# Gated linear attention, sample part: the gate halves of value chunks 0 and 7 are copied by VectorE into float32 tiles in SBUF, and their products move from slots 4 and 6 to slots 1 and 3

## The chip, the cores and the metric

The kernel runs on all 8 cores of one Trainium2 chip. Each core computes its own share (two prompt sequences and one sample), nothing is exchanged, and the time is that of the slowest core, in microseconds on the device. Every time below is from the slowest core of one profiled execution unless the text says otherwise.

## The reference: what is computed

One layer of a hybrid backbone: a half-step feed-forward block, a token mixer (four heads of gated linear attention, GLA, and sixteen SSD heads), a second half-step feed-forward block, and a final norm. The change lies in the GLA heads. For one head, with the keys and queries of width 128 and values of width 256:

```python
q, k, v, r, af, ab, z, xbc, dtf, dtb = jnp.split(h @ lw['w_in'], split_idx, axis=-1)
g = jnp.cumsum(log_a, axis=2)                   # log_a = log_sigmoid(lr @ w_a2 + b_a) / 16
q_i = q * jnp.exp(g - g_ref);  k_i = k * jnp.exp(g_ref - g)
scores = jnp.where(causal, einsum(q_i, k_i), 0.0)
o_intra = einsum(scores, v);  chunk_kv = einsum(k_state, v)
state = state * dec_c[..., None] + kv_c         # over the chunks, forward and backward
o_inter = einsum(q * jnp.exp(g), prev)
o = _rmsnorm(o_f + flip(o_b), lw['gla_norm_w']) * jax.nn.silu(r)
```

`v` is the value, `r` the gate of the same 256 columns. The kernel computes both with one product of a chunk's 128 tokens: 512 columns, `v` on the left, `r` on the right.

## The kernel before, in words

Each core holds 1536 tokens: 512 of two prompt sequences (mixer part `w = 0`) and 1024 of one sample (`w = 1`, `is2d`), both in chunks of 128. Activations stay in SBUF in transposed form (`xT`, `hT`), weights come in blocks through four slots in SBUF that GpSimd loads. Every engine has its own program, written out by hand in one order; `at(name, key)` is a semaphore value to wait for, `inc` raises it. PSUM has eight banks. `begin(kind, ...)` takes a bank and waits until what was in it has been read: the table `banks` says which signal frees which kind (`"vr": "rs"` means that the bank of a value product is free when ScalarE has written `rs`). The front of a head takes banks 3 to 7 in turn (`begin_front`), so a product waits for the reader of the product five places ahead of it.

A GLA head of the sample is done in 14 slots (`NS`). In slot `s` each engine first does the back of head `h - 1` (`gla_back`), then the front of head `h` (`gla_front`). Chunks go in the order 0, 7, 1, 6, 2, 5, 3, 4. The tables of the constructor say what falls in which slot:

- `gate_s`: gate products (TensorE, L723), then ScalarE exp and ln (L1120, L1122), then VectorE `lh`, `ll` (L1467, L1469).
- `qk_s`: `q` and `k` projections (L573 by way of `acc`), copied by ScalarE one slot later (`qT`, `kT`, L1126).
- `d1_s`: the cumulated log gates (eight 128x128 products), two exponentials on ScalarE (`Eq`, `Ek`, L1133, L1134), and on VectorE the block that makes `qi` and `ki` (L1480 to L1487).
- `vr_s`: the product of value and gate of a chunk, eight 128x512 products (L746 by way of L573). One slot later VectorE copies the left half (`vtok`, L1472).
- `rs_s`: ScalarE's Silu of the right half, straight from PSUM (L1137). Silu and Exp lie in different tables of ScalarE, so ScalarE loads a table before the first Silu of a head and before the first Exp of the next.
- `kt_s`: transposes of `ki` (L752) and score products `cF`, `cB` (L757), copied by VectorE as `kit` and `comb` (L1501 to L1508).
- `chain_s`: the chunk products `kv` of the head before (L771), VectorE's state update `Sg` (L1534), ScalarE's scaled copy of the state `Sgst` (L1152).
- `po_s`: the head's output products `po`, ScalarE's sums of squares (L1158 to L1163), VectorE's `og` (L1546), and four slots later the transposes `ot` (L799), copied as `oT` (L1167).

GpSimd multiplies the gates `rs` by the norm weight once per head (L1864) and issues the weight loads; SyncE loads the states.

Of the kernel before, what the change touches and what calls it, by code (L numbers as in the profile page):

```python
# [7 lines left out]
F32 = mybir.dt.float32  # L8
# [17 lines left out]
class Signals:  # L26
# [18 lines left out]
    def inc(self, name, *key):  # L45
        return self._up(1, name, key)
# [57 lines left out]
def view(sb, off, nelem, dt):  # L104
    a = sb[:, off // 4:(off + nelem * _esize(dt)) // 4]
    return a if dt == F32 else a.bitcast(dt)
# [25 lines left out]
def program(table):  # L132
# [38 lines left out]
    with contextlib.ExitStack() as es:  # L171
# [3 lines left out]
        at, inc, dma = sig.at, sig.inc, sig.dma  # L175
        banks = Banks(ps, sig, table.get("banks", {}), {
# [97 lines left out]
        class Mix:  # L274


            def __init__(self, w, T0, NT, seqs, v, is2d):
# [35 lines left out]
                if is2d:  # L313
                    self.qT = [hT[:, c4, 0:512] for c4 in range(2)]
                    self.kT = [hT[:, 2 + c4, 0:512] for c4 in range(2)]
                    self.ki = [[c4v(hT[:, 4 + 2 * d + c4, 0:512]) for c4 in range(2)] for d in range(2)]
                    assert MA.off <= 68672 + 2048
                    Sg1 = view(sb, MA.base + 68672 + 2048, 512, F32)
                    self.Sg = [[[a[:, 256 * d:256 * d + 256] for a in (cst[:, 640:1152], Sg1)] for d in range(2)]]
                else:  # L320
                    self.qT, self.kT = [MA.take(512, BF16)], [MA.take(512, BF16)]
                    self.ki = [[c4v(MA.take(512, BF16))] for _ in range(2)]
                    self.Sg = [[[MA.take(256, F32)] for _ in range(2)] for _ in seqs]
# [69 lines left out]
                if is2d:  # L393
                    self.NS = 14
                    self.gate_s = {0: [(0, 0)], 1: [(1, 0)], 2: [(0, 1)], 3: [(1, 1)]}
                    self.qk_s = {0: [("q", 0)], 1: [("k", 0)], 2: [("q", 1)], 3: [("k", 1)]}
                    self.d1_s = {2: [(0, 0)], 3: [(1, 0)], 4: [(0, 1)], 5: [(1, 1)]}
                    self.vr_s = {4: [0], 6: [7], 7: [1], 8: [6], 9: [2], 10: [5], 11: [3], 12: [4]}
                    self.rs_s = {7: [0, 7], 8: [1], 9: [6], 10: [2], 11: [5], 12: [3], 13: [4]}
                    self.kt_s = {8: [0], 9: [1]}  # L400
                    self.chain_s = {0: [0, 1], 1: [2], 2: [3, 4], 3: [5], 4: [6, 7]}
                    self.po_s = {4: [1], 5: [2, 0], 6: [3]}
                    self.po_bank = [2, 0, 1, None]
                    self.ot_bank = [2, 0, 1, 2]
                    self.xc_s = {s: [divmod(s, 2)] for s in range(12)}
                else:
                    self.NS = 9
                    self.gate_s = {0: [(0, 0), (1, 0)]}
                    self.qk_s = {0: [("q", 0)], 1: [("k", 0)]}
                    self.d1_s = {2: [(0, 0), (1, 0)]}  # L410
                    self.vr_s = {2: [0], 3: [1], 4: [2], 5: [3]}
                    self.rs_s = {5: [0, 1], 6: [2], 7: [3]}
                    self.kt_s = {6: [0]}
                    self.chain_s = {0: [0], 1: [1]}
                    self.po_s = {3: [0], 4: [1]}
                    self.po_bank = [2, 0]
                    self.ot_bank = [1, 2]
                    self.xc_s = {s: [(s, 0)] for s in range(6)}
# [54 lines left out]
            def first(self, d, c):  # L473

                return any(init == "zero" and c == (cs[0] if d == 0 else cs[-1]) for cs, init, _ in self.seqs)

            def gstate(self, si, d, i):
                return self.Sg[si][d][i % len(self.Sg[si][d])]
# [84 lines left out]
        def pe_prog(e):  # L563
# [150 lines left out]
            def begin_front(kind, *key):  # L714
                return begin(kind, *key, bank=3 + banks.next(5))

            def gla_front(M, h, s):
# [23 lines left out]
                for c in M.vr_s.get(s, ()):  # L741
                    sB = slots.of(("B", w, h), 8, 512)
                    if c == 0:
                        e.wait_ge(*slots.landed(("B", w, h)))
                    bk = begin_front("vr", w, h, c)
                    acc(bk, [(hT[:, k, M.chunk(c)], sB[:, k, :]) for k in range(8)]).then_inc(*inc("f_vr", w, h, c))  # L746
                for c4 in M.kt_s.get(s, ()):
                    for d in range(2):
# [316 lines left out]
        def act_prog(e):  # L1065
# [46 lines left out]
            def gla_front(M, h, s):  # L1112
# [21 lines left out]
                    e.activation(M.T_Ek[n % 2], bk3, AF.Exp, scale=1.0 / 16).then_inc(*inc("Ek", w, h, d, c4))  # L1134
                for c in M.rs_s.get(s, ()):
                    e.wait_ge(*at("vtok", w, h, c))
                    e.activation(M.rs[b][:, c, :], banks.of("vr", w, h, c)[:, 256:512], AF.Silu).then_inc(*inc("rs", w, h, c))  # L1137

            def gla_back(M, h, s):
                w, b = M.w, h % 2  # L1140
# [207 lines left out]
        def dve_prog(e):  # L1348
# [109 lines left out]
            def gla_front(M, h, s):  # L1458
# [10 lines left out]
                    e.tensor_tensor(ll, lf, lh, ALU.subtract).then_inc(*inc("ll", w, h, d, c4))  # L1469
                for c in M.vr_s.get(s - 1, ()):  # L1470
                    e.wait_ge(*at("f_vr", w, h, c))
                    e.tensor_copy(M.vtok[b][:, c, :], banks.of("vr", w, h, c)[:, 0:256]).then_inc(*inc("vtok", w, h, c))  # L1472
                for d, c4 in M.d1_s.get(s - 1, ()):
                    n = 2 * c4 + d
                    Eq, Ek, cs = M.T_Eq[n % 2], M.T_Ek[n % 2], slice(c4 * 4, c4 * 4 + 4)
# [594 lines left out]
```

## Time and profile before

| | us |
|---|---|
| median of 3 runs | 1487.61 (1487.42 to 1487.76) |
| the profiled execution's own time | 1488.83 |
| its span on the slowest core (core 7) | 1487.2 |
| TensorE busy | 1327.9 (89%) |
| ScalarE busy | 626.4 (42%) |
| VectorE busy | 603.4 (41%) |
| GpSimd busy | 131.6 (9%) |
| fronts of sample heads 1, 2 and 3, start to start | 43.59, 42.35, 43.47 |

The busy shares are means over stages with different limits. TensorE works nearly without a pause in the feed-forward parts (from 72 to 430 us, and from 1141 us on); in the mixer it waits for VectorE and ScalarE at places that the rows below name. In the timeline rows the number in brackets is how long the engine stood idle ahead of the row, and what ended it.

### The profile page before, as it was taken

What the parts mean: (1) busy time and instruction counts of PE and PEld (TensorE: products, weight loads), DVE (VectorE), ACT (ScalarE), POOL (GpSimd) and SP (SyncE); (2) the same over time, 40 slices, a digit from 0 to 9 for tenths busy, and PEclk for the clock granted to TensorE, in tenths of its full rate; (3) what the DMA queues carried; (4) which work ended last, traced back from release to release, by engine and by line L of the source; (5) the groups of instructions that cost most, each with busy time, mean ns of one, the idle gap of its engine ahead of it and who ended that gap; (6) DMA issues with size and microseconds to landing.
All of it is one profiled execution on the core that took longest, in us unless ns stands there. A gap on an engine that the chain in (4) does not pass through costs nothing.

```text
span 1487.2 us, 25256 instructions; the slowest of 8 cores (1476.9 to 1487.2 us)
## 1 busy us (share of the span) xinstructions
PE 1327.9 (89%) x8780; PEld 680.2 (46%) x8780; DVE 603.4 (41%) x1134; ACT 626.4 (42%) x1470; POOL 131.6 (9%) x158
## 2 busy tenths in 40 slices
PE   1399999999989888779888899898799999999998
PEld 1144444444434445444444445554554444444445
DVE  2032221111247736556666443855865222211124
ACT  2362111100367637725677516866758211110014
POOL 1000000000001112201011102204000000000000
PEclk8599999999999999989899899999999999999999
DMA  7836447555154673221222232110104333212213
GB/s 157 168 95 113 86 86 142 102 99 95 32 89 80 125 137 71 62 48 32 51 50 51 58 72 72 30 30 1 30 2 85 58 57 57 48 27 51 41 48 142
DMA packets 24451, 107.11 MB, mean 72 GB/s; under 512 B 2663, under 2 KB 6152, under 8 KB 16136
## 3 DMA queue, kind: packets, MB, share of 16 engines
q0 software_dynamic: 13664, 85.24, 31.6%
q1 hardware_dynamic: 10664, 20.25, 3.9%
q8 instruction: 75, 1.23, 0.3%
q14 instruction: 48, 0.39, 0.1%
HBM read 180.23 MB, written 10.49 MB: 128 GB/s over the span
## 4 chain that ended last, share of the span: by engine, by line
PE 71%; ACT 9%; issue 7%; DVE 6%; DMA 4%; POOL 2%; DVEq 0%; ACTq 0%; SPq 0%; POOLq 0%
PE PS L573 34%; PE PS L606 29%; ACT SB L1215 3%; DMA SB<-ffn_w_in 2%; PE PS L827 2%; POOL SB L1845 2%; DVE SB L1678 1%; DMA SB<-consts 1%; PE PS L591 1%; DMA SB<-w_mod 1%; PE PS L661 1%; DVE SB L1373 1%; DMA SB<-xin 1%; ACT SB L1074 1%; ACT L1120 1%
## 5 line engine op out<-in xcount | busy, mean ns | idle before, releaser
L573 PE MATMUL PS<-SB 128*128 128x512 bf16 (+5 forms) x3770 | 627.2, 321 | 49.7 <-DMA SB<-w_mod 22.9
L606 PE MATMUL PS<-SB 128*128 128x512 bf16 x2112 | 463.8, 382 | 14.9 <-DMA SB<-ffn_w_in 10.6
L573 PEld LDWEIGHTS PS<-SB 128*128 128x128 bf16 x3770 | 301.5, 99 | 346.7 <-issue 79.9
L606 PEld LDWEIGHTS PS<-SB 128*128 128x128 bf16 x2112 | 207.3, 98 | 266.5 <-issue 23.2
L1386 DVE TENSOR_TENSOR SB<-SB,PS 128x512 bf16<-128x512 f32 x132 | 89.9, 687 | 366.1 <-PE PS L606 337.5
L1110 ACT ACTIVATE SB<-PS 128x512 f32<-128x512 f32 x132 | 77.8, 597 | 336.2 <-PE PS L606 336.2
L1379 DVE SCALAR_TENSOR_TENSOR SB<-PS,SB 128x512 f32<-128x512 f32 x95 | 71.0, 750 | 201.6 <-PE PS L573 201.4
L1215 ACT ACTIVATE SB<-PS,SB 128x128 f32<-128x128 f32 x384 | 108.0, 380 | 15.9 <-DVE SB L1678 8.4
L1678 DVE TENSOR_TENSOR SB<-SB 128x512 bf16<-128x512 f32 x96 | 71.0, 742 | 28.0 <-ACT SB L1215 28.0
L1074 ACT ACTIVATE SB<-SB 128x512 bf16<-128x512 f32 x72 | 39.4, 616 | 95.8 <-DVE SB L1379 83.4
L1085 ACT ACTIVATE SB<-SB 128x512 bf16<-128x512 f32 x72 | 51.7, 801 | 33.3 <-DVE SB L1359 24.8
L1845 POOL TENSOR_TENSOR SB<-SB 128x512 bf16<-128x512 bf16 x44 | 54.0, 1255 | 95.3 <-DVE SB L1601 62.5
L1373 DVE TENSOR_TENSOR SB<-SB 128x512 f32<-128x512 f32 x72 | 45.8, 687 | 28.0 <-ACT SB L1080 27.7
L1321 ACT ACTIVATE SB<-PS 128x512 bf16<-128x512 f32 x24 | 14.3, 596 | 99.1 <-PE PS L661 99.1
L895 PE MATMUL PS<-SB 128*128 128x128 bf16 x384 | 54.3, 222 | 0.0
L897 PE MATMUL PS<-SB 128*128 128x128 bf16 x384 | 54.3, 222 | 0.0
L1817 POOL DMA_DIRECT2D SB<-ffn_w_in x22 | 11.7, 533 | 388.5 <-PE PS L606 267.7
L897 PEld LDWEIGHTS PS<-SB 128*128 128x128 bf16 x384 | 38.1, 99 | 12.0 <-issue 1.1
L1864 POOL TENSOR_TENSOR SB<-SB 128x1024 bf16<-128x1024 bf16 x12 | 25.5, 2134 | 202.4 <-ACT SB L1137 202.4
L955 PE MATMUL PS<-SB 128*128 128x64 bf16 x384 | 27.3, 194 | 16.6 <-DVE SB L1678 16.0
L892 PE MATMUL PS<-SB 128*128 128x512 bf16 x96 | 37.3, 388 | 3.7 <-ACT SB L1215 3.3
L1152 ACT ACTIVATE SB<-SB 128x256 bf16<-128x256 f32 x80 | 35.2, 499 | 11.3 <-DVE SB L1534 10.5
(170 smaller groups left out, 1105.0 us busy)
## 6 DMA issues: line engine op xcount, KB each, us to landing
SB<-ffn_w_in POOLq DMA_DIRECT2D x22, 1024.0 KB, 9.0
SB<-w_mod POOLq DMA_DIRECT2D x18, 1024.0 KB, 12.4
SB<-ffn_w_out POOLq DMA_DIRECT2D x16, 704.0 KB, 7.1
SB<-w_b POOLq DMA_DIRECT2D x8, 1024.0 KB, 9.2
SB<-w_out POOLq DMA_DIRECT2D x8, 1024.0 KB, 9.2
SB<-xin SPq DMA_DIRECT2D x6, 1024.0 KB, 8.1
y<-SB SPq DMA_DIRECT2D x12, 512.0 KB, 2.7
SB<-w_a POOLq DMA_DIRECT2D x8, 512.0 KB, 6.8
```

What stands on the lines that cost most here:

```text
L573: ins = e.matmul(out, lhsT, rhs, start=(i == 0), stop=(i == last))
L606: ins = e.matmul(bk, sv[:, k, c0:c0 + 128], hT[:, k, t * 512:(t + 1) * 512], start=(k == 0), stop=(k == 7))
L895: e.matmul(o_, M.dtah[:, c, c0 + h4:c0 + h4 + 1].to_broadcast([128, 128]), TRIb[d], start=False, stop=False)
L897: ins = e.matmul(o_, M.dtal[:, c, c0 + h4:c0 + h4 + 1].to_broadcast([128, 128]), TRIb[d], start=False, stop=(h4 == 3))
L1074: e.activation(sq[:, k], xT[:, k, t * 512:(t + 1) * 512], AF.Square).then_inc(*inc("sq", i, t, k))
L1110: e.activation(tmp[n % 3], banks.of("g", i, b, jj, t), AF.Silu).then_inc(*inc("sgt", i, b, jj, t))
L1215: ins = e.activation(M.T_eL[ui % 2][:, h4, :], banks.of("bb", w, g, u)[:, h4 * 128:(h4 + 1) * 128], AF.Exp, bias=M.SM[:, d, 0, c, hh:hh + 1])
L1373: e.tensor_tensor(tmp_of(i, n), xT[:, k, t * 512:(t + 1) * 512], rstd_of(i, t), ALU.mult) \
L1379: e.scalar_tensor_tensor(xs, banks.of("o", *key), gatT[:, i, m, v:v + 1], xs, ALU.mult, ALU.add) \
L1386: e.tensor_tensor(actT[:, 2 * b + jj, t * 512:(t + 1) * 512], tmp[n % 3], banks.of("u", i, b, jj, t), ALU.mult).then_inc(*inc("actT", i, b ...
L1678: e.tensor_tensor(M.T_scr[ui % 2], M.T_eL[ui % 2], M.CB[:, c, :].unsqueeze(1).to_broadcast([128, 4, 128]), ALU.mult).then_inc(*inc("scr", ...
L1845: e.tensor_tensor(v3(M.T_xw[si][d]), v3(M.x_tok[:, c, :]), bc3(M.SM[:, d, 2, c, :]), ALU.mult) \
```

## The change

The sample part's value products of chunks 0 and 7 are issued in slots 1 and 3 (before: 4 and 6), those of chunks 1, 6 and 2 one slot earlier each (6, 7, 8 for 7, 8, 9). For chunks 0 and 7 VectorE copies the right half too, right behind `vtok`, into a float32 tile `kept` in SBUF, and the bank is free from that copy (`rc`) on. Their Silu stays in slot 7 and reads `kept`; the Silus of chunks 1, 6 and 2 go one slot earlier. The prompt part keeps its tables.

```diff
@@ banks
-            "row": "bcT", "af": "afT", "dtp": "dt_raw", "q": "qT", "k": "kT", "kt": "kit", "vr": "rs",
+            "row": "bcT", "af": "afT", "dtp": "dt_raw", "q": "qT", "k": "kT", "kt": "kit", "vr": "rs", "vk": "rc",
@@ Mix.__init__
+                    self.kept = {c: view(sb, MA.base + 68672 + 1024 * n, 256, F32) for n, c in enumerate((0, 7))}
...
-                    self.vr_s = {4: [0], 6: [7], 7: [1], 8: [6], 9: [2], 10: [5], 11: [3], 12: [4]}
-                    self.rs_s = {7: [0, 7], 8: [1], 9: [6], 10: [2], 11: [5], 12: [3], 13: [4]}
+                    self.vr_s = {1: [0], 3: [7], 6: [1], 7: [6], 8: [2], 10: [5], 11: [3], 12: [4]}
+                    self.rs_s = {7: [0, 7, 1], 8: [6], 9: [2], 10: [5], 12: [3], 13: [4]}
@@ Mix
+            def value_kind(self, c):
+                return "vk" if c in self.kept else "vr"
@@ pe_prog, gla_front
-                    bk = begin_front("vr", w, h, c)
+                    bk = begin_front(M.value_kind(c), w, h, c)
@@ act_prog, gla_front
+                    if c in M.kept:
+                        e.wait_ge(*at("rc", w, h, c))
-                    e.activation(M.rs[b][:, c, :], banks.of("vr", w, h, c)[:, 256:512], AF.Silu).then_inc(*inc("rs", w, h, c))
+                    e.activation(M.rs[b][:, c, :], M.kept[c] if c in M.kept else banks.of("vr", w, h, c)[:, 256:512], AF.Silu) \
+                        .then_inc(*inc("rs", w, h, c))
@@ dve_prog, gla_front
-                    e.tensor_copy(M.vtok[b][:, c, :], banks.of("vr", w, h, c)[:, 0:256]).then_inc(*inc("vtok", w, h, c))
+                    vr = banks.of(M.value_kind(c), w, h, c)
+                    e.tensor_copy(M.vtok[b][:, c, :], vr[:, 0:256]).then_inc(*inc("vtok", w, h, c))
+                    if c in M.kept:
+                        if h > 0:
+                            e.wait_ge(*at("rs", w, h - 1, c))
+                        e.tensor_copy(M.kept[c], vr[:, 256:512]).then_inc(*inc("rc", w, h, c))
```

The line numbers of the changed kernel are higher: its L578 is L573 of before, L728 is L723, L757 is L752, L762 is L757, L776 is L771, L804 is L799; on VectorE L1475 and L1477 are L1467 and L1469, L1481 is L1472 (`vtok`), L1493 to L1500 are L1480 to L1487, L1547 is L1534; L1485 is the new copy.

First place, TensorE, slots 2 and 3 of a sample head's front (head 2 of before, from the chunk product `kv` that opens slot 3: `kv`, gate product of the second half, `k` of the second half, cumulated gates `d1`). Before:

```order
L771 MATMUL PS<-SB 128x256 [waits s_vtok,s_Sg]
L771 MATMUL PS<-SB 128x256
L723 MATMUL PS<-SB 128x128 [waits s_gate_e]
L723 MATMUL PS<-SB 128x128 x3
L573 MATMUL PS<-SB 128x512 [waits s_kT]
L573 MATMUL PS<-SB 128x512 x7
L573 MATMUL PS<-SB 128x128 [waits s_ll,s_gate_e]
L573 MATMUL PS<-SB 128x128 x7
```

Now, at the same place:

```order
L776 MATMUL PS<-SB 128x256 [waits s_vtok,s_Sg]
L776 MATMUL PS<-SB 128x256
L728 MATMUL PS<-SB 128x128 [waits s_kT]
L728 MATMUL PS<-SB 128x128 x3
L578 MATMUL PS<-SB 128x512 [waits s_rc]
L578 MATMUL PS<-SB 128x512 x7
L578 MATMUL PS<-SB 128x128 [waits s_ll,s_gate_e]
L578 MATMUL PS<-SB 128x128 x7
L578 MATMUL PS<-SB 128x512 [waits s_qT]
L578 MATMUL PS<-SB 128x512 x7
```

The last two rows are the value product of chunk 7, which stood in slot 6. Because the value product of chunk 0 has taken a bank in slot 1, the gate product now waits for the copy of the first `k` (`kT`) in place of `gate_e`, and the second `k` for the new copy `rc`.

Second place, TensorE, slots 7 and 8 (the last value product of slot 7, the transposes `ot` of the head before, and slot 8 with its value product, the transposes of `ki` and the score products). Before:

```order
L573 MATMUL PS<-SB 128x512 [waits s_Ek]
L573 MATMUL PS<-SB 128x512 x7
L799 MATMUL PS<-SB 128x128 [waits s_og]
L799 MATMUL PS<-SB 128x128 x3
L573 MATMUL PS<-SB 128x512 [waits s_rs]
L573 MATMUL PS<-SB 128x512 x7
L752 MATMUL PS<-SB 128x128 [waits s_ki,s_Ek]
L752 MATMUL PS<-SB 128x128 x3
L752 MATMUL PS<-SB 128x128 [waits s_ki,s_og]
L752 MATMUL PS<-SB 128x128 x3
L757 MATMUL PS<-SB 128x128 [waits s_rs]
L757 MATMUL PS<-SB 128x128 x3
```

Now:

```order
L578 MATMUL PS<-SB 128x512 [waits s_rc]
L578 MATMUL PS<-SB 128x512 x7
L804 MATMUL PS<-SB 128x128 [waits s_og]
L804 MATMUL PS<-SB 128x128 x3
L578 MATMUL PS<-SB 128x512 [waits s_Ek]
L578 MATMUL PS<-SB 128x512 x7
L757 MATMUL PS<-SB 128x128 [waits s_ki,s_Ek]
L757 MATMUL PS<-SB 128x128 x3
L757 MATMUL PS<-SB 128x128 [waits s_ki,s_og]
L757 MATMUL PS<-SB 128x128 x3
L762 MATMUL PS<-SB 128x128 [waits s_rs]
L762 MATMUL PS<-SB 128x128 x3
```

The value product of slot 8 was chunk 6 and waited for a Silu (`rs`); it is chunk 2 now and waits for an exponential (`Ek`). The transposes and score products behind it wait for the same names as before.

Third place, VectorE, slots 2 to 4 of the same front (after the four state updates of slot 2). Before:

```order
L1467 CAST SB<-SB 128x512 [waits s_lf]
L1469 TENSOR_TENSOR SB<-SB 128x512 [waits s_lh]
L1534 SCALAR_TENSOR_TENSOR SB<-SB,PS 128x256 [waits s_f_kv,s_Sg,s_Sgst] x2
L1467 CAST SB<-SB 128x512 [waits s_lf,s_f_d1]
L1469 TENSOR_TENSOR SB<-SB 128x512 [waits s_lh]
L1480 COPY SB<-SB 128x8 [waits s_qT,s_kT,s_Eq]
L1481 TENSOR_TENSOR SB<-SB 128x512
L1483 TENSOR_TENSOR SB<-SB 128x512 [waits s_Ek]
L1485 COPY SB<-SB 128x4 [waits s_qi0]
L1487 COPY SB<-SB 128x4 [waits s_ki0]
L1534 SCALAR_TENSOR_TENSOR SB<-SB,PS 128x256 [waits s_f_kv,s_Sg,s_Sgst] x2
```

Now, from the same instruction on:

```order
L1477 TENSOR_TENSOR SB<-SB 128x512 [waits s_lh]
L1481 CAST SB<-PS 128x256 [waits s_f_vr]
L1485 COPY SB<-PS 128x256 [waits s_rs]
L1547 SCALAR_TENSOR_TENSOR SB<-SB,PS 128x256 [waits s_f_kv,s_Sg,s_Sgst] x2
...
L1498 COPY SB<-SB 128x4 [waits s_qi0]
L1500 COPY SB<-SB 128x4 [waits s_ki0]
L1547 SCALAR_TENSOR_TENSOR SB<-SB,PS 128x256 [waits s_f_kv,s_Sg,s_Sgst] x2
L1481 CAST SB<-PS 128x256 [waits s_f_vr]
L1485 COPY SB<-PS 128x256 [waits s_rs]
L1493 COPY SB<-SB 128x8 [waits s_qT,s_kT,s_Eq]
```

The pair `vtok`, `rc` of chunk 0 stands between `ll` and the state update of slot 3, that of chunk 7 between the state update of slot 4 and the `qi`, `ki` block of that slot.

## Rows read from the trace of the kernel before

**Rows 1.** The page, chain that ended last: shares by engine
```profile
PE 71%; ACT 9%; issue 7%; DVE 6%; DMA 4%; POOL 2%; DVEq 0%; ACTq 0%; SPq 0%; POOLq 0%
```

**Rows 2.** Stretches, sample heads 1, 2, 3: length; busy PE, PEld, DVE, ACT, POOL; clock; DMA
```profile
702.27:745.86 43.59, 36.57 (x232) 19.89 (x231) 27.57 (x69) 29.49 (x74) 5.31 (x5) 0.88 0.21 44
745.86:788.21 42.35, 35.33 (x232) 18.95 (x231) 27.37 (x69) 29.49 (x74) 5.31 (x5) 0.92 0.22 45
788.21:831.68 43.47, 36.46 (x244) 20.07 (x244) 27.84 (x69) 29.49 (x75) 5.57 (x5) 0.88 0.22 43
```

**Rows 3.** Timeline, TensorE, front of head 2: start, length, line, count [idle before, releaser]
```profile
748.56 1.90 PE L573 MATMUL PS<-SB 128*128 128x512 bf16 x8
750.29 0.38 PE L771 MATMUL PS<-SB 128*128 128x256 bf16 x2
752.97 0.38 PE L771 MATMUL PS<-SB 128*128 128x256 bf16 x2 [2.29 <-DVE SB L1534]
...
753.61 3.89 PE L573 MATMUL PS<-SB 128*128 128x512 bf16 x16
...
760.28 0.38 PE L771 MATMUL PS<-SB 128*128 128x256 bf16 x2
...
770.60 0.38 PE L799 MATMUL PS<-SB 128*128 128x128 bf16 x4 [0.64 <-DVE SB L1546]
774.75 3.53 PE L573 MATMUL PS<-SB 128*128 128x512 bf16 x8 [3.77 <-ACT SB L1137]
```

**Rows 4.** Timeline, ScalarE, same stretch
```profile
756.54 0.58 ACT L1126 ACTIVATE SB<-PS 128x512 bf16<-128x512 f32 x1
...
763.23 0.91 ACT L1152 ACTIVATE SB<-SB 128x256 bf16<-128x256 f32 x2 [1.34 <-DVE SB L1534]
...
770.51 0.60 ACT L1133 ACTIVATE SB<-PS 128x512 f32<-128x512 f32 x1
...
772.93 1.28 ACT L1137 ACT_TABLE_LOAD   x1
774.22 0.38 ACT L1137 ACTIVATE SB<-PS 128x256 bf16<-128x256 f32 x1
```

**Rows 5.** Timeline, VectorE, same stretch
```profile
757.27 0.69 DVE L1469 TENSOR_TENSOR SB<-SB 128x512 bf16<-128x512 f32 x1
...
762.65 0.87 DVE L1534 SCALAR_TENSOR_TENSOR SB<-SB,PS 128x256 f32<-128x256 f32 x2
...
771.21 0.17 DVE L1480 COPY SB<-SB 128x8 f32<-128x8 f32 x1 [0.86 <-ACT SB L1133]
...
774.97 0.87 DVE L1546 SCALAR_TENSOR_TENSOR SB<-PS,SB 128x256 bf16<-128x256 f32 x2
```

**Rows 6.** Stretches of TensorE: length, busy, granted clock, DMA share, GB/s
```profile
442.00:444.00 2.00, 2.00 (x6) 0.50 0.65 135
680.00:682.00 2.00, 0.95 (x13) 1.00 0.34 70
754.40:757.29 2.89, 2.89 (x14) 0.50 1.06 221
774.84:778.11 3.27, 3.27 (x8) 0.50 0.00 0
```

**Rows 7.** Instructions by line: duration in ns, min/median/max, and forms
```profile
L1472 DVE CAST SB<-PS x48: 410/424/426, 450.4 to 831.2; 128x256 bf16<-128x256 f32 x48
L1752 DVE COPY SB<-PS x2: 241/332/424, 17.4 to 17.8; 128x256 f32<-128x256 f32 x1, 128x80 f32<-128x80 f32 x1
```

**Rows 8.** Timeline, TensorE, front of head 0 of the sample
```profile
681.98 10.18 PE L573 MATMUL PS<-SB 128*128 128x512 bf16 x64 [0.76 <-ACT SB L1126]
...
696.56 3.61 PE L573 MATMUL PS<-SB 128*128 128x512 bf16 x16 [0.26 <-ACT SB L1137]
```

**Rows 9.** Load of the first value block: GpSimd's timeline, and the page's DMA issues (last number: us to landing)
```profile
658.26 0.53 POOL L1817 DMA_DIRECT2D SB<-w_b  x1 [40.80 <-PE PS L573]
SB<-w_b POOLq DMA_DIRECT2D x8, 1024.0 KB, 9.2
```

More of the change, by code:

```diff
@@ L320, in __init__ @@
                 else:
+                    self.kept = {}
                     self.qT, self.kT = [MA.take(512, BF16)], [MA.take(512, BF16)]
```

## The prediction

> **What bounds the kernel now.** I read four views, in this order. The chain that ended last comes first: TensorE holds 71% of it, and ScalarE and VectorE together 15% [rows 1]. So the end is set by TensorE's work and by the places where TensorE waits for the other two. Second, the stretches of the three fronts of the sample that run beside a back (heads 1 to 3): each lasts 42.35 to 43.59 us, of which TensorE is busy 35.3 to 36.6 and ScalarE and VectorE under 30 [rows 2]. No engine is full; the order sets the length. Third, the timeline of TensorE in head 2 shows where it waits: 2.29 us in slot 2 for a state update, 0.64 us for the first `og`, and 3.77 us in slot 8, where the value product of chunk 6 wants the bank of chunk 0's, which the Silu frees [rows 3]. Together these are 6.7 us; heads 1 and 3 show the same three waits within 0.02 us. The Silu is late because ScalarE works without a pause from 764 us on and only then loads its table (772.93, 1.28 us) and does the first Silu at 774.22 [rows 4]. Fourth, the clock: after both long waits TensorE runs at 1.2 GHz for about 3 us (0.50 of full speed) [rows 6]. The slot 8 product shows it, 3.53 us long, where the same eight products at full speed take 1.73 (the next row starts that much after 748.56) [rows 3].
>
> Per product of 512 columns that is 0.216 us, per 128 columns 0.054. I walk through head 2 with these, in the clock time of the trace.
>
> **Slots 1 and 2.** The product of chunk 0 (1.73 us) starts at 750.29 and ends at 752.02; the state update was waited for until 752.97 anyway [rows 3]. Cost nothing: it lies wholly in the 2.29 us; without that cover it would be 1.73 us. The wait shrinks to about 0.75 us, so I expect no low clock behind it: the 16 products that took 3.89 us [rows 3] take 1.73 + 0.43. The next chunk product `kv` (before at 757.29) is then done at 756.0.
>
> **Slot 3, two new waits.** The gate product wants `kT`: 756.54 + 0.58 = 757.1 [rows 4], an idle 1.1 us. The second `k` wants the copy `rc`. VectorE ends `ll` so that its next can start at 757.87 (0.60 after 757.27 [rows 5]); then come `vtok` and `rc`. The copy from PSUM of this size took 0.42 us, the cast as well [rows 7]; two in a row start 0.34 apart. So `rc` ends at 758.63 and `k` starts at 758.7. Behind it stand `k`, `d1` and the product of chunk 7, 1.73 + 0.43 + 1.73 = 3.9 us, and only then the chunk product of slot 4: 762.6, where it was 760.28 [rows 3]. VectorE's state update that needs it ran at 762.65 [rows 5]; now it starts at 763.05. That is the price of slot 3: **+0.4 us**, since the 2.3 us of TensorE are hidden by VectorE's own work but for this rest. ScalarE waited 1.34 us for just this update [rows 4], so it is 0.4 later too, and it has no further idle time up to the table load, so all behind it moves by 0.4.
>
> The pair of copies for chunk 7 (0.76 us) follows that update on VectorE and ends at 764.7. The block behind them wants `Eq`, which ScalarE ends at 765.5 (two scaled copies, 0.91, a copy, 0.58, and an exponential, 0.60 [rows 4], overlapping by 0.1 each). So this pair costs nothing; without that cover, 0.76. Reading 256 float32 from SBUF in the Silu costs ScalarE about 0.45 (two such copies in 0.91 [rows 4]) against 0.38; there are two, ahead of a Silu that waits for VectorE, so nothing.
>
> For the copy I weigh a rule. The row says 0.42 us for each half, 0.84 for both [rows 7]. The Trainium skill, "VectorE: DVE Perf Modes", section "Rules for kernel authors", says to work on a matmul's output in PSUM as it is, and to copy it to SBUF only when many operations follow. Here one Silu follows, so by that rule the eight copies are spent for nothing, at 0.34 each 2.7 us if they all lay on the path; by the walk above one per head does.
>
> **Slots 4 to 7.** TensorE has from 762.6 the three `po` groups and `d1` pairs, held once by the state update (764.1), then the products of chunks 1 and 6 (3.5 us), and is through at 769.9. The transposes `ot` start when `og` is there, 770.60 before [rows 3], 771.0 now. One product more than before is done by then; that is the gain.
>
> **Slot 8, what is late next.** The product of chunk 2 needs only an exponential and runs to 773.0. The first transposes of `ki` follow (their bank wants the last `Ek`, 770.51 + 0.49 + 0.59 + 0.4 = 772.0 [rows 4]). The second transposes want the bank of the last `po`, thus the last `og`. Before, that ran at 774.97 for 0.87 us [rows 5], behind a block that waited 0.86 us for ScalarE at 771.21 [rows 5], so it too moves by 0.4: 776.25, and TensorE goes on at 776.4. The Silu wait of 3.77 us becomes an `og` wait of about **3.1 us**, but 1.73 us more work lies ahead of it. Behind it: the score products wait until 777.2 for the Silu of chunk 6, the next transposes until 778.1 for that of chunk 2, and the product of chunk 5 until 779.3 for `comb` (VectorE's four copies after 776.85, some 2.4 us). Then three products (5.2), two chunk products (0.55): the next head starts at 785.1 in place of 788.21 [rows 2], **3.1 us earlier** at full clock.
>
> **The clock behind that wait.** 3.1 us lies between 2.29 and 3.77, and both were followed by about 3 us at 1.2 GHz [rows 6]. I take it that the low level comes again. It meets 24 products of 128 columns (1.3 us at full speed, doubled), 0.3 of it under the waits just named: +1.0. So head 2 gains 2.1 and lasts 40.25 us. Heads 1 and 3 last 1.2 and 1.1 us longer now, at a mean clock of 0.88 against 0.92 [rows 2]; with the long wait turned into work all three should be alike, so they gain 3.3 and 3.2.
>
> **Head 0** has no back; its waits are small (0.76 and 0.26 [rows 8]). The product of chunk 7 ends there at 687.3 only, VectorE stands at its copy, and the `ki` blocks shift by up to 2 us; the same walk sets the product of chunk 5 at 696.8 in place of 696.56 [rows 8]: **+0.25**. The value block is needed three slots earlier; its load is issued at 658.26 and takes some 9.2 us [rows 9], and slot 1 comes at 677, so no wait.
>
> **Sum**: -3.3 - 2.1 - 3.2 + 0.25 = -8.35. The profiled execution took 1488.83 (span 1487.2, so 1.6 around it), that is 1480.5; the median of before lies 1.2 lower at 1487.61, so I predict **1479.3**.
>
> **Bounds of what the trace doesn't show.** Low clock nowhere: each head gains 1.0 more, -11.35, 1476.3. Low clock in slot 3 too: see the first rival.
>
> **Rival 1: the clock falls in slot 3.** Three waits (0.75, 1.1, 1.1 us) fall within 6.5 us, close to half of it idle. For it: both long waits brought the low level. Against it: at 680 us TensorE was busy 0.95 of 2.00 us and kept full speed [rows 6]. If it falls, `k` and `d1` take 3 us at half speed, 1.5 us per head, passed on one for one through the state update and ScalarE: -8.35 + 4.5 = -3.85, 1483.8. The Trainium skill, "TensorE: Matmul & The Clock Gate", section "A second HAM failure mode: psum-queue depth-cycling", tells of a kernel whose many short waits between groups, as it went round the banks, made the clock swing; that speaks for this rival.
>
> **Rival 2: no change.** As rival 1, and the low level after the `og` wait lasts as in heads 1 and 3 now (1.2 us more in each head), while head 0 loses 0.4: -3.85 + 3.6 + 0.15 = -0.1, 1487.5.
>
> **Rival 3: slower, by the low clock in slot 3 alone.** At 442 us TensorE, fully busy, still ran at 0.50 [rows 6]. If the low level covers `k`, `d1` and the product of chunk 7 whole, the 3.9 us become 7.8 and the shift of the state update 0.4 + 3.9. It decides from 2.1 us of added shift (2.5 in all) on, where the head's gain is gone; at 3.9 each head loses 1.8 us: 5.4 + 0.25, 1493.3.
>
> **Chances.** The forecast 0.50, rival 1 0.25, rival 2 0.15, rival 3 0.10. 0.2% (3 us) is about what can be told from no change, so faster 0.75, same 0.15, slower 0.10. The range takes the forecast with its full-clock end, rival 1, and most of the way to rival 2: 1475.5 to 1487.0. The likeliest case alone: 1476.3 to 1481.5.
>
> **What would show it.** In TensorE's timeline of heads 1 to 3: no wait for L1137 in slot 8; waits of about 1.1 us for L1126 and for the new copy in slot 3; about 3 us for L1546 ahead of the second transposes; fronts of about 40 us. Wrong would be: a wait of more than 2 us in slot 3; the state update of slot 4 more than 1 us later against the head's start; low clock between slots 3 and 5; head 0 longer by over 1 us; or a wait for L1137 that stays.

## The result: 1484.62 us, 0.2% faster, less than half of what was forecast

The changed kernel takes 1484.62 us (median of 15 runs); before it took 1487.79 in the same session (15 runs). The ratio is 0.9979, with a 95% interval of 0.9972 to 0.9987: a gain of 3.2 us where 8.35 were forecast. The profiled execution took 1484.62 us; its slowest core is core 4, with a span of 1483.1. In some executions one die is in a slower state, with a lower clock; the ratios are taken without these, the medians over all executions, so the two can differ by 0.1%.

Page of the changed kernel, busy time of each engine:

```profile
PE 1323.0 (89%) x8780; PEld 679.6 (46%) x8780; DVE 604.6 (41%) x1142; ACT 626.0 (42%) x1470; POOL 131.8 (9%) x158
```

The shares hardly differ from before. Stretches of the changed kernel on core 4, fronts of heads 0 to 3 (columns as in [rows 2]), and then the front of head 2 on core 6:

```profile
672.44:702.13 29.69, 27.21 (x184) 14.11 (x181) 20.20 (x52) 15.74 (x31) 1.47 (x2) 1.00 0.20 37
702.13:744.87 42.74, 35.29 (x231) 19.88 (x231) 27.84 (x71) 29.14 (x74) 5.31 (x5) 0.92 0.22 44
744.87:785.69 40.82, 33.70 (x231) 19.22 (x230) 27.66 (x71) 29.07 (x74) 5.30 (x5) 0.96 0.22 46
785.69:827.08 41.39, 34.00 (x244) 19.73 (x244) 28.06 (x72) 29.29 (x75) 5.66 (x5) 0.96 0.23 46
```

```profile
744.00:783.25 39.25, 31.90 (x227) 18.08 (x231) 27.65 (x71) 29.05 (x74) 5.31 (x5) 1.00 0.24 48
```

Against [rows 2] heads 1, 2 and 3 are 0.85, 1.53 and 2.17 us shorter (head 3 to the same end as there, 826.99), and head 0 is 0.68 longer than its 29.01 of before. That is -3.9 on the slowest cores; over all eight cores the mean of the four fronts together fell from 157.73 to 154.61, -3.1. That this equals the measured gain of 3.2 is in part chance. Behind the fronts (from the end of head 3's to the end of the span) the cores take 656.0 us in the mean, 0.9 more than before (655.1), and the slowest core of before reached its first front 0.8 us later (673.26 against 672.44). The reader is to see the seventh number, the granted clock, next to the length: 42.74 at 0.92, 40.82 at 0.96, 39.25 at 1.00, for the same instructions. In these fronts each 0.04 less is one stretch of some 3.3 us at 1.2 GHz (half the speed: 3.3/2 of 41 is 0.04). On seven cores the fronts look as on core 4; core 6 has no such stretch in head 2, but two in head 3 (43.12 us at 0.92).

Timeline of TensorE, changed kernel, core 4: slot 3 of head 1, then slots 2 to 8 of head 2:

```profile
715.40 5.73 PE L578 MATMUL PS<-SB 128*128 128x512 bf16 x24 [1.13 <-DVE SB L1485]
...
751.99 0.38 PE L776 MATMUL PS<-SB 128*128 128x256 bf16 x2 [0.57 <-DVE SB L1547]
...
752.62 2.35 PE L578 MATMUL PS<-SB 128*128 128x512 bf16 x16
...
756.28 0.38 PE L728 MATMUL PS<-SB 17*128 17x128 bf16 x4 [1.10 <-ACT SB L1131]
757.79 4.06 PE L578 MATMUL PS<-SB 128*128 128x512 bf16 x24 [1.13 <-DVE SB L1485]
761.69 0.38 PE L776 MATMUL PS<-SB 128*128 128x256 bf16 x2
...
770.26 0.38 PE L804 MATMUL PS<-SB 128*128 128x128 bf16 x4 [0.91 <-DVE SB L1559]
...
775.65 0.38 PE L757 MATMUL PS<-SB 128*128 128x128 bf16 x4 [3.05 <-DVE SB L1559]
...
776.46 0.38 PE L762 MATMUL PS<-SB 128*128 128x128 bf16 x4 [0.20 <-ACT SB L1144]
...
777.22 1.00 PE L757 MATMUL PS<-SB 128*128 128x128 bf16 x8
...
779.29 6.03 PE L578 MATMUL PS<-SB 128*128 128x512 bf16 x24
```

The 3.77 us for the Silu of [rows 3] are gone; in their place stand 3.05 us for `og` (L1559), and in slot 3 the two waits of 1.10 and 1.13 us. Slot 3 lasts 4.06 us in head 2 and 5.73 in head 1, behind the same wait. Three stretches at the low level, in head 1 (slot 3, then behind slot 8's wait) and in head 2 (behind slot 8's wait), columns as in [rows 6]:

```profile
715.90:719.10 3.20, 3.20 (x14) 0.50 0.03 5
736.50:739.60 3.10, 3.10 (x25) 0.50 0.02 5
777.40:780.60 3.20, 3.20 (x24) 0.50 0.02 5
```

Timeline of VectorE, changed kernel, head 2:

```profile
756.90 0.42 DVE L1481 CAST SB<-PS 128x256 bf16<-128x256 f32 x1
757.23 0.41 DVE L1485 COPY SB<-PS 128x256 f32<-128x256 f32 x1
...
762.31 0.87 DVE L1547 SCALAR_TENSOR_TENSOR SB<-SB,PS 128x256 f32<-128x256 f32 x2 [1.20 <-PE PS L776]
```

### The profile page after: what moved, and what is told of

The parts are those of the page before. It is cut to its first block, busy times and chain, and to the rows that moved or that the text cites. A ratio compares the mean times of both kernels' runs of the same rounds, so it can differ in the third digit from the quotient of the medians.

```text
span 1483.1 us, 25278 instructions; the slowest of 8 cores (1474.6 to 1483.1 us)
## 1 busy us (share of the span) xinstructions
PE 1323.0 (89%) x8780; PEld 679.6 (46%) x8780; DVE 604.6 (41%) x1142; ACT 626.0 (42%) x1470; POOL 131.8 (9%) x158
## 4 chain that ended last, share of the span: by engine, by line
PE 71%; ACT 9%; DVE 7%; issue 7%; DMA 4%; POOL 2%; DVEq 0%; ACTq 0%; SPq 0%; POOLq 0%
PE PS L578 34%; PE PS L611 30%; ACT SB L1223 3%; DMA SB<-ffn_w_in 2%; PE PS L832 2%; POOL SB L1858 2%; DVE SB L1691 1%; DMA SB<-consts 1%; PE PS L596 1%; DMA SB<-w_mod 1%; PE PS L666 1%; DVE SB L1381 1%; ACT SB L1079 1%; DMA SB<-xin 1%; ACT SB L1160 1%
## 5 line engine op out<-in xcount | busy, mean ns | idle before, releaser
L578 PE MATMUL PS<-SB 128*128 128x512 bf16 (+5 forms) x3770 | 620.4, 319 | 42.6 <-DMA SB<-w_mod 23.9
L578 PEld LDWEIGHTS PS<-SB 128*128 128x128 bf16 x3770 | 301.2, 99 | 334.7 <-issue 64.0
```

Of the source, the lines that this page charges most:

```text
L578: ins = e.matmul(out, lhsT, rhs, start=(i == 0), stop=(i == last))
```

## The experiments

A table of the timed results first (4 to 15 executions each). The kernel before was run beside each, with medians of 1487.14 to 1487.94, and each ratio is to those. "Fronts" are heads 0 to 3 summed, "behind" is the time from there to the end of the span, both means over the cores of the profiled execution; "clock" is that of heads 1, 2, 3 on most cores.

| kernel | us | ratio to before (95%) | fronts | behind | clock |
|---|---|---|---|---|---|
| before | 1487.79 | | 157.7 | 655.1 | .88 .92 .88 |
| changed | 1484.62 | 0.9979 (0.9972 to 0.9987) | 154.6 | 656.0 | .92 .96 .96 |
| 1 copies only | 1487.67 | 1.0002 (0.9992 to 1.0012) | 156.6 | 656.7 | .96 .96 .88 |
| 2 chunk 0 only | 1488.81 | 1.0011 (1.0001 to 1.0021) | 158.9 | 655.4 | varies |
| 3 changed, product repeated in slot 8 | 1486.83 | 0.9998 (0.9987 to 1.0008) | 154.5 | 656.8 | .96 .96 .92 |
| 4 copies ahead of `lh`, `ll` | 1478.24 | 0.9941 (0.9928 to 0.9954) | 148.3 | 655.7 | .96 1.0 .96 |
| 5 chunk 5 in slot 8 | 1481.50 | 0.9955 (0.9942 to 0.9969) | 149.4 | 656.5 | .96 .96 .92 |
| 6 both 4 and 5 | 1471.60 | 0.9893 (0.9879 to 0.9906) | 140.5 | 656.1 | 1.0 1.0 1.0 |
| 7 as 4, product repeated in slot 8 | 1476.57 | 0.9924 (0.9910 to 0.9937) | 145.2 | 657.2 | 1.0 1.0 1.0 |
| 8 before, product repeated in slot 7 | 1481.06 | 0.9955 (0.9942 to 0.9969) | 151.5 | 655.5 | .96 .96 .96 |
| 9 as 8, `k` repeated in slot 1 too | 1480.62 | 0.9955 (0.9940 to 0.9971) | 150.0 | 655.6 | 1.0 1.0 1.0 |
| 10 as 6, `qT`, `kT` ahead on ScalarE | 1473.22 | 0.9912 (0.9897 to 0.9926) | 143.6 | 655.7 | .96 1.0 1.0 |

No edit changes an instruction of the part behind the fronts, and yet its length differs: it too has short stretches at the low level, at places that change from kernel to kernel. Granted clock of TensorE from 1025 to 1065 us on core 0, experiment 4, then experiment 7 (columns as in [rows 6]); behind the fronts this core takes 655.8 us in the first and 657.5 in the second:

```profile
1025.00:1065.00 40.00, 29.08 (x390) 1.00 0.12 25
```

```profile
1025.00:1065.00 40.00, 29.04 (x350) 0.91 0.15 28
```

So up to some 2 us of a difference between two times can arise there, and what an edit does is read from the fronts.

### 1. The copies without the moves

```diff
-                    self.vr_s = {1: [0], 3: [7], 6: [1], 7: [6], 8: [2], 10: [5], 11: [3], 12: [4]}
-                    self.rs_s = {7: [0, 7, 1], 8: [6], 9: [2], 10: [5], 12: [3], 13: [4]}
+                    self.vr_s = {4: [0], 6: [7], 7: [1], 8: [6], 9: [2], 10: [5], 11: [3], 12: [4]}
+                    self.rs_s = {7: [0, 7], 8: [1], 9: [6], 10: [2], 11: [5], 12: [3], 13: [4]}
```

> The copies of the changed kernel without its moves: the products stand in slots 4 and 6 as before, only their banks are freed by VectorE's copy. Theory A (the gain comes from freeing the bank; the long wait of slot 8 goes over to the og of the last po, and the clock falls behind it all the same): in slot 8 no wait for the Silu L1137 ahead of a product, but one of about 3.5 us for og ahead of the second transposes; heads 1 to 3 at 41 to 42.5 us; 1484 to 1486 us, so at least half of the change's gain. Rival B (the gain comes from the products' work done in the idle time of slots 1 and 3): no gain, 1487 to 1489 us.

No gain in time; the fronts are 1.1 us shorter together, less than the part behind them is longer (1.6). Timeline of TensorE, core 5, head 2, the waits of slots 2 and 8:

```profile
750.75 0.38 PE L776 MATMUL PS<-SB 128*128 128x256 bf16 x2 [2.29 <-DVE SB L1547]
...
773.80 0.58 PE L757 MATMUL PS<-SB 128*128 128x128 bf16 x4 [3.38 <-DVE SB L1559]
```

The copies alone take the Silu wait of 3.77 us away, and an `og` wait of 3.38 us stands there at once. Of the 3.1 us by which the change shortens the fronts, at most 1.1 come with the freed bank by itself; the rest came only with the products issued ahead of that wait.

### 2. Chunk 0 moved, chunk 7 not

```diff
-                    self.vr_s = {1: [0], 3: [7], 6: [1], 7: [6], 8: [2], 10: [5], 11: [3], 12: [4]}
-                    self.rs_s = {7: [0, 7, 1], 8: [6], 9: [2], 10: [5], 12: [3], 13: [4]}
+                    self.vr_s = {1: [0], 6: [7], 7: [1], 8: [6], 9: [2], 10: [5], 11: [3], 12: [4]}
+                    self.rs_s = {7: [0, 7], 8: [1], 9: [6], 10: [2], 11: [5], 12: [3], 13: [4]}
```

> Chunk 0's product moves to slot 1, chunk 7's stays in slot 6, both are copied. Theory A: chunk 0 lies in the idle time of slot 2 as in the changed kernel, and slot 3 loses the 1.73 us of chunk 7 that shifted the state update of slot 4, so the og comes about 0.4 us earlier per head, while one product less lies ahead of the og wait; 1483.5 to 1485.5 us, as the changed kernel within 1 us. Rival B (moves make the gain, each its share): half of the gain, 1486 us.

A little slower than before, where both theories had a gain. Timeline of TensorE, core 1: head 0, then head 1, slots 3 and 8:

```profile
692.96 0.38 PE L762 MATMUL PS<-SB 128*128 128x128 bf16 x4 [1.55 <-DVE SB L1485]
...
716.11 3.73 PE L578 MATMUL PS<-SB 128*128 128x512 bf16 x16 [1.13 <-DVE SB L1485]
...
734.14 0.59 PE L757 MATMUL PS<-SB 128*128 128x128 bf16 x4 [3.56 <-DVE SB L1559]
```

All the waits of the change are there (1.13 in slot 3, 3.56 in slot 8), with one product less ahead of slot 8, and head 0 pays 1.5 us or more. Moving chunk 0 alone doesn't pay; chunk 7 alone was not run.

### 3. The changed kernel, with work in slot 8's wait

The product of chunk 2 is issued twice in heads 1 to 3; the values stay the same, 1.73 us of TensorE work are added per head.

```diff
                     bk = begin_front(M.value_kind(c), w, h, c)
+                    if M.is2d and h > 0 and c == 2:
+                        acc(bk, [(hT[:, k, M.chunk(c)], sB[:, k, :]) for k in range(8)])
                     acc(bk, [(hT[:, k, M.chunk(c)], sB[:, k, :]) for k in range(8)]).then_inc(*inc("f_vr", w, h, c))
```

> The changed kernel with the eight matmuls of chunk 2's product issued twice in heads 1 to 3 (the second overwrites the first with the same values): 1.73 us of useless work per head just ahead of the og wait of 3.05 us. Theory A (the low clock behind that wait costs about 1.5 us per head): the wait shrinks to 1.3 us, the clock stays at full speed in slots 8 to 12, heads 2 and 3 last about 39.3 us and head 1 about 41; about 4 to 5 us faster than the changed kernel, 1480 us. Rival C (the wait itself is the cost and the clock plays no part): no change, 1484.6 us. Rival D (more work, longer): 1486 us and more.

Timeline of TensorE, core 3, head 2, slots 3, 8 and behind:

```profile
755.99 5.73 PE L578 MATMUL PS<-SB 128*128 128x512 bf16 x24 [1.13 <-DVE SB L1487]
...
775.50 0.38 PE L759 MATMUL PS<-SB 128*128 128x128 bf16 x4 [1.32 <-DVE SB L1561]
...
778.35 5.34 PE L578 MATMUL PS<-SB 128*128 128x512 bf16 x24
```

Behind slot 8 TensorE now keeps full speed (24 products in 5.34), but slot 3 takes 5.73 us in place of 4.06: the low stretch has moved there, the front stays at 0.96 and gains nothing. Head 1 is 1.5 us shorter than in the changed kernel (one low stretch fewer), head 3 on most cores 1.6 longer (one more), so the fronts together are as long as there (154.5 and 154.6). The 4 to 5 us of Theory A did not come; the time is 2.2 us longer, 0.8 of it behind the fronts. The clock isn't tied to the one long wait.

### 4. VectorE makes `vtok` and `rc` ahead of `lh` and `ll`

```diff
+                for c in M.vr_s.get(s - 1, ()):
+                    e.wait_ge(*at("f_vr", w, h, c))
...
+                        e.tensor_copy(M.kept[c], vr[:, 256:512]).then_inc(*inc("rc", w, h, c))
                 for d, c4 in M.gate_s.get(s, ()):
...
-                for c in M.vr_s.get(s - 1, ()):
...
```

> The changed kernel with VectorE's copies vtok and rc ahead of lh and ll in a slot (they stood behind them), which in slot 2 puts them into VectorE's idle time. Theory A: the second k no longer waits 1.13 us for the copy, the state update of slot 4 comes 0.4 us earlier, and the low clock that head 1 shows in slot 3 may stay away; heads 0.4 to 0.5 us shorter, head 0 up to 1 us, head 1 up to 1.7 more: 1481 to 1483.5 us. Rival E (the waits of slot 3 lie beside other work and cost nothing): no change, 1484.6 us.

Fronts of heads 1 and 2 on core 0, then of head 2 on core 5:

```profile
694.44:734.32 39.88, 33.54 (x231) 19.51 (x231) 28.17 (x71) 29.12 (x74) 5.30 (x5) 0.96 0.24 48
734.32:772.77 38.45, 32.11 (x231) 18.07 (x231) 27.74 (x71) 29.04 (x74) 5.30 (x5) 1.00 0.24 49
```

```profile
743.44:784.17 40.73, 34.56 (x231) 20.13 (x231) 28.08 (x71) 29.07 (x74) 5.31 (x5) 0.92 0.22 46
```

No wait for `rc` is left. At full clock the front shrinks by 0.8 us (39.25 to 38.45), and on most cores heads 1 and 2 have one low stretch less each: the fronts together are 6.3 us shorter than in the changed kernel, and so is the time (6.4; 5.7 by the ratios), more than the 1.1 to 3.6 us expected and nearly twice what the change itself brought. Cores 3 and 5 run head 2 of this same program with a low stretch of twice the length (granted clock 0.51 from 772.3 to 779.1 us on core 5), 2.3 us longer, although every wait of TensorE ahead of it in the head is the same to 0.01 us on cores 0 and 5 (0.57, 1.10, 0.54, 0.90 or 0.91, 3.04 or 3.05).

### 5. Chunk 5's product into slot 8's wait

```diff
-                    self.vr_s = {1: [0], 3: [7], 6: [1], 7: [6], 8: [2], 10: [5], 11: [3], 12: [4]}
-                    self.rs_s = {7: [0, 7, 1], 8: [6], 9: [2], 10: [5], 12: [3], 13: [4]}
+                    self.vr_s = {1: [0], 3: [7], 6: [1], 7: [6], 8: [2, 5], 11: [3], 12: [4]}
+                    self.rs_s = {7: [0, 7, 1], 8: [6, 2], 9: [5], 12: [3], 13: [4]}
```

> The changed kernel with chunk 5's product in slot 8 behind chunk 2's, thus useful work in the wait of 3.05 us for og; its Silu stays one slot behind. Theory A (the new wait of slot 8 is a place where TensorE's work was lacking): the wait shrinks to 1.3 us, the score products then wait about 0.7 us longer for Silus, so about 1 us less per head at full clock, and what the clock gives on top: 1479 to 1482 us. Rival F (everything behind the wait is held by comb and the Silus, not by TensorE): no change, 1484.6 us.

Slot 8 of head 2 on core 0:

```profile
770.42 0.63 PE L757 MATMUL PS<-SB 128*128 128x128 bf16 x8 [1.54 <-DVE SB L1559]
```

The `og` wait falls from 3.05 to 1.54 us, filled with work that the head needs where experiment 3 put repeated work. Heads 1 and 2 last 39.9 and 39.3, both still at 0.96, so a low stretch is left in each, and head 3 has two. Core 1 runs head 1 at full clock, in 38.24 us: 1.0 less than the 39.25 of the changed kernel, as Theory A had it. The time, 1481.5, lies in its range too.

### 6. Both

The edits of 4 and of 5 together; of 5 the line of the products:

```diff
+                    self.vr_s = {1: [0], 3: [7], 6: [1], 7: [6], 8: [2, 5], 11: [3], 12: [4]}
```

> The two edits together: copies ahead of lh and ll on VectorE (e4), and chunk 5's product in slot 8 (e5). Theory A: the gains add, as they lie in different slots: 1474 to 1477 us. Rival: the clock falls at another place of the same head, and no more than e4's time comes out, 1478 us.

Front of head 2 on core 0, and its slot 8 on core 7:

```profile
732.11:769.15 37.04, 32.01 (x227) 17.99 (x230) 27.64 (x71) 29.10 (x74) 5.29 (x5) 1.00 0.24 51
```

```profile
768.28 0.63 PE L757 MATMUL PS<-SB 128*128 128x128 bf16 x8 [1.56 <-DVE SB L1559]
```

Six of eight cores stay at full clock through all three heads (cores 1 and 7 show 0.96 in heads 1 and 3, 1.5 us each). 1471.6 us beats both kernels, 16 us under before, and is 2.4 us better than the expectation, since most low stretches went with the waits. At full clock the front is 2.2 us shorter than that of the changed kernel (37.04 against 39.25), 0.4 more than the 0.8 of experiment 4 and the 1.0 of experiment 5 add up to.

### 7. As 4, with work in slot 8's wait

The edit of 4, and this one of 3:

```diff
+                    if M.is2d and h > 0 and c == 2:
+                        acc(bk, [(hT[:, k, M.chunk(c)], sB[:, k, :]) for k in range(8)])
```

> The kernel e4 (copies ahead on VectorE) with chunk 2's product issued twice in heads 1 to 3, so that in both slots 3 and 8 less than 1.4 us of waiting stands in one piece. Theory G (the low clock follows the share of idle time over a longer stretch than one wait; in e3 the filled wait of slot 8 only moved the low stretch to slot 3): with both places filled it stays away in all three heads, each lasts 38.5 us, 1475 to 1476.5 us. Rival: a low stretch stays in every other head as in e4, 1478 us.

Front of head 2 on core 0:

```profile
739.60:778.14 38.54, 33.68 (x235) 18.86 (x239) 27.75 (x71) 29.07 (x74) 5.31 (x5) 1.00 0.24 49
```

Clock 1.00 in every head on every core. The front is as long as in experiment 4 at full clock (38.45), so what its fronts gain over experiment 4 (3.1 us) is the clock alone, bought with work that computes nothing new. Of this the time shows 1.7 us, as the part behind the fronts is 1.5 us longer. In experiment 3 the same edit moved the low stretch; without the wait for `rc` it removes it.

### 8. The kernel before, with work in its Silu wait

```diff
                     bk = begin_front("vr", w, h, c)
+                    if M.is2d and h > 0 and c == 1:
+                        for _ in range(2):
+                            acc(bk, [(hT[:, k, M.chunk(c)], sB[:, k, :]) for k in range(8)])
```

> The kernel before with chunk 1's product issued three times in heads 1 to 3 (the last has the right values): 3.46 us of useless work in the 3.77 us in which TensorE waits for the Silu. Theory A (about 1.6 us per head of the time before were low clock behind this wait, more in heads 1 and 3): 5 us faster than before, 1482.5 to 1484 us, though nothing useful is done earlier. Rival C (the clock plays no part): no change, 1487.8 us. Rival (the low stretch moves to another place of the head, as in e3): within 1.5 us of before.

Timeline of TensorE, core 3, head 2, slots 2 and 8:

```profile
749.41 0.38 PE L774 MATMUL PS<-SB 128*128 128x256 bf16 x2 [2.30 <-DVE SB L1537]
750.04 4.02 PE L573 MATMUL PS<-SB 128*128 128x512 bf16 x16
...
771.21 1.89 PE L573 MATMUL PS<-SB 128*128 128x512 bf16 x8 [1.12 <-ACT SB L1140]
```

3.5 us of repeated products per head, no other edit, and the kernel is 6.4 us faster than before beside it (1487.46): twice the gain of the change, and somewhat more than Theory A had. The fronts are 6.2 us shorter, so the gain lies there. One low stretch is left, in slot 2 (16 products in 4.02 us, where 2.35 are full speed).

### 9. As 8, slot 2's wait filled too

```diff
-                    acc(bk, [(sA[:, k, c0:c0 + 128], hT[:, k, M.tok(tl)]) for k in range(8)]) \
+                    for _ in range(2 if M.is2d and h > 0 and (kind, tl) == ("k", 0) else 1):
+                        ins = acc(bk, [(sA[:, k, c0:c0 + 128], hT[:, k, M.tok(tl)]) for k in range(8)])
+                    ins \
```

> The kernel e8 (before, with useless repeats of chunk 1's product) with the k product of slot 1 issued twice too, 1.73 us of useless work in the 2.29 us of slot 2. Theory H (a low stretch costs only where TensorE sets the pace: the one in slot 2 of before fell on q and d1, which nobody waited for): the low stretch of slot 2 vanishes, all three heads run at full clock, and their length stays 40.7 us; 1481 us, no change against e8. That makes 40.7 us the full-clock length of the kernel before, against 39.25 of the changed one. Rival: each low stretch costs its 1.6 us, heads of 39.1 us, 1476 us.

Fronts of heads 1 and 2, core 5:

```profile
700.62:740.83 40.21, 37.09 (x256) 20.30 (x255) 27.20 (x69) 29.40 (x74) 5.32 (x5) 1.00 0.24 47
740.83:781.03 40.20, 37.09 (x256) 20.27 (x255) 27.29 (x69) 29.39 (x74) 5.30 (x5) 1.00 0.23 47
```

The old order at full clock lasts 40.2 us. The low stretch of slot 2 had cost only 0.5 us per head (40.7 to 40.2), where Theory H had nothing and its rival 1.6; presumably because VectorE and ScalarE set the pace there, which no run isolates. The one behind the Silu wait cost the rest: 42.35 to 40.7 in head 2. The time is the same within its interval as in experiment 8, though the fronts are 1.5 us shorter.

### 10. As 6, ScalarE copies `qT` and `kT` ahead of the gates' exp and ln

```diff
+                for kind, tl in M.qk_s.get(s - 1, ()):
+                    e.wait_ge(*at("f_" + kind, w, h, tl))
...
                 for d, c4 in M.gate_s.get(s, ()):
...
-                for kind, tl in M.qk_s.get(s - 1, ()):
...
```

> The kernel e6 (copies ahead on VectorE, chunk 5 in slot 8) with ScalarE's copies qT and kT ahead of the gate's exp and ln in a slot. Theory: kT is ready 1.2 us earlier in slot 2, so the 1.1 us that TensorE waits for it in slot 3 goes, while ln and with it lh and ll of the same slot come 0.5 us later; the state update of slot 4 comes up to 0.6 us earlier: 1 to 2 us faster than e6, 1470 us. Rival I (the later lh and ll take it back, as they stand ahead of the state updates on VectorE): no change or up to 1.5 us slower, 1471.5 to 1473 us.

Timeline of TensorE, core 0, head 2, slots 3 to 5:

```profile
750.21 0.38 PE L728 MATMUL PS<-SB 17*128 17x128 bf16 x4 [0.37 <-ACT SB L1122]
...
758.16 6.03 PE L578 MATMUL PS<-SB 128*128 128x256 bf16 x41 [2.21 <-DVE SB L1547]
```

The wait for `kT` shrinks to 0.37, but exp and ln, which VectorE's chain of state updates sits behind, come later, and TensorE waits 2.21 us for a state update. At full clock heads 1 to 3 last 1.0 us longer than in experiment 6 (38.05 and 37.07 in head 2) and head 0 0.6 us less. Most cores also have a low stretch in head 1. The fronts are 3.0 us longer together, the time 1.6 us, with intervals of the ratios that overlap. Rival I had it so.

## Why the prediction missed: the clock term, and head 0

**The waits and the walk at full clock: close.** The Silu wait went, and its place was taken by the waits for `kT`, `rc`, `og` and Silu 6 where the walk had them, each within 0.2 us (1.10, 1.13, 0.91 and 3.05, 0.20 us). The copies took 0.41 to 0.42 us each as forecast. The walk gave 39.24 us for head 2 at full clock; core 6 lasted 39.25. That it is so close is partly luck: by the end of the `og` wait core 6 was 0.2 us behind the walk (30.76 us into the head for 30.54), and the two small waits that the walk had behind it, for the Silu of chunk 2 and for `comb`, were shorter by as much.

**State update of slot 4: 0.25 us more than forecast.** It starts 17.44 us into the head (762.31 - 744.87); before it was 16.79 (762.65 - 745.86), so +0.65 for a forecast +0.4. It follows the start of its chunk product (761.69) by 0.62 us, where the walk had left 0.45; the rest is that product's own 0.1.

**The step that failed: "The clock behind that wait".** I put one low stretch at +1.0 us per head and took heads 1 and 3 to be alike with head 2, at 40.25. Both were wrong. First the size: one low stretch costs 1.57 us (40.82 on core 4 against 39.25 on core 6, same slot 8 wait). My +1.0 counted only the 24 products of 128 columns, as if the low level began with the first of them. It began 1.6 us after the wait had ended (at full speed from 775.65, slow from 777.22 on), cost some 0.9 us there, and went on into the products of 512 columns behind them, which I had priced at full speed: 24 of them took 6.03 us from 779.29 on, where experiment 3 has 5.34, so 0.7 more. Then the number: I took every head to have one low stretch. Head 1 has two on every core (clock 0.92), the other in slot 3 (5.73 in place of 4.06 us), which is what I had as rival 1 and named as a sign of being wrong; it lasts 42.74, 3.5 over the full clock. Against my 40.29, 40.25 and 40.27 the three heads miss by 2.45, 0.57 and 1.03, together 4.05 of the 4.5 us missed on the slowest cores. The remaining 0.43 is head 0.

**What I compared with was wrong too.** I counted the new head's 3.1 us gain against 42.35, a length that held two low stretches. Experiment 9 gives the old order 40.2 at full clock, so the order itself gains 1.0 us per head (40.2 to 39.25), less 0.68 in head 0: some 2.2 us. (The repeated products cost little by themselves: 38.54 us in experiment 7 against 38.45 in experiment 4, at full clock.) The other 1.0 us of the time's gain, 1.7 of the slowest core's, is clock (in heads 1 to 3 one or two low stretches fewer on most cores). The walk had mixed the two: its full-clock gain contained the low clock of before.

**Head 0: +0.68 in place of +0.25.** TensorE, changed kernel, core 4, head 0 (before: [rows 8]):

```profile
682.67 10.13 PE L578 MATMUL PS<-SB 128*128 128x512 bf16 x64 [0.54 <-DVE SB L1485]
...
694.11 0.71 PE L762 MATMUL PS<-SB 128*128 128x128 bf16 x8 [0.87 <-ACT SB L1144]
...
696.42 5.34 PE L578 MATMUL PS<-SB 128*128 128x512 bf16 x24 [0.48 <-DVE SB L1521]
```

The product of chunk 5 starts 23.98 us into the head, before 23.30. The walk had missed that the scores would wait 0.87 us for a Silu (before: 0.25) and the product of chunk 5 another 0.48 for `comb` (before: 0.26, for a Silu).

**The rivals.** Rival 1 (clock falls in slot 3 too) gave 1483.8, nearest to the measured 1484.6, but its mechanism came in one head of three, so that its number fits is luck: it has three low stretches in slot 3 where the runs have one, and the low stretches behind slot 8, which it too had too small, make up for the other two. Its 1.5 us for a low stretch was nearly the right size (slot 3 takes 1.67 us more). I gave it 0.25, since TensorE had kept full speed at 680 us [rows 6]. That row stood alone in head 0, where little else is idle. The Trainium skill, "TensorE: Matmul & The Clock Gate", section "A second HAM failure mode: psum-queue depth-cycling", tells of short waits between groups of matmuls that make the clock swing. The trace agrees in head 1's slot 3 and in experiment 3, where the longest wait left in head 2 was 1.32 us. Experiment 7 shows the other half: without the one wait of 1.13 us in slot 3, and with slot 8 filled, no front is low on any core. Rival 2 (no change) and rival 3 (all of slot 3 low) did not come: slot 3 pays 1.67 us, not 3.9.

**The rule against the copies.** The Trainium skill, "VectorE: DVE Perf Modes", section "Rules for kernel authors", would leave a matmul's output in PSUM unless many operations follow. Experiment 1 agrees as far as it goes: the copies alone bring nothing. But the copy frees a bank, and with the order of experiment 6 the kernel is 16 us faster than before with the same eight copies. How much of that an order without the copies could reach was not tried.

**What stays open.** What decides whether a stretch of low clock comes. It is not one wait of a given length: the same program, with the same waits to 0.01 us, has a full-clock head 2 on six cores and a long low stretch on two (experiment 4). These runs show only that with fewer and shorter waits close to each other it came more rarely. Nor was it tried how far the fronts would shrink with slot 8's rest of 1.56 us filled by other real work.

## What to carry to other kernels

Price a change of order at full clock on both sides before you take the difference: here experiment 9, the old order with its idle places filled by repeated products, tells 1.0 us of true gain per head where the trace suggested 3.1. When a new wait stands on an engine whose next work sits behind something that it could have done in idle time, swap the two first (experiment 4 alone took the gain over before from 3 us to 9). A wait of TensorE costs at most its length and, when its clock falls behind it, 0.5 to 1.9 us more here, depending on whether other engines set the pace at that place; so close several small ones together and look at the clock after each, on all cores and in the stages behind.

## What was unexpected of the hardware

Repeated products made the kernel faster: 3.5 us of them per head in idle time took 6.4 us off 1487.46 (experiment 8), by leaving one stretch at 1.2 GHz per front (clock 0.96) where there had been two or three (0.92, 0.88). Taking idle time away in one place moved the low stretch to another, 19 us earlier in the head (experiment 3). The clock differs between cores that run the same instructions with waits equal to 0.01 us (core 5 and core 0 in experiment 4). And an edit in the fronts changed where the clock was low more than 200 us later (experiment 7 against 4).
